# Inverting the delta-rule blocks: 32x32 diagonal blocks on VectorE over two partitions instead of 16x16, with fewer merge steps on TensorE

### What is the reference?

```python
def hybrid_layer(x, ...):
    h = rmsnorm(x, norm1_g)
    proj = h @ w_in                      # split into the inputs of four mixers
    o_a = gated_deltanet(...)            # 4 heads, chunks of 64
    o_b = moba_attention(...)            # 4 heads of 64
    o_c = mla_attention(...)             # 4 heads
    o_d = s5_ssm(...)                    # 16 groups, 64 states each
    x = x + jnp.concatenate([o_a, o_b, o_c, o_d], axis=-1) @ w_out
    h = rmsnorm(x, norm2_g)
    gate, val = jnp.split(causal_dwconv(h @ ffn_w_up, ffn_conv_w), 2, axis=-1)
    return x + (jax.nn.silu(gate) * val) @ ffn_w_down

# in gated_deltanet, for each head and chunk (c = 64):
lower = jnp.where(strict, beta[..., :, None] * kk * decay, 0.0)
tmat = lower + jnp.eye(c, dtype=f32)
sol = lax.linalg.triangular_solve(tmat, rhs, left_side=True, lower=True, unit_diagonal=True)
```

### Which lines change?

Diagonal blocks are 32x32 now, so merges of level 4 go: `m1.0.4`, `m1.1.4`, `m2.0.4` and `m2.1.4` leave the list. All other steps stay in their order. There are 64 blocks for 128 partitions; partition b has columns 0 to 15 of an inverse and partition 64 + b columns 16 to 31, both with the block's own coefficients. The two column halves go back in two transfers with rows of 16 elements. `z.1` goes, and `z.0` computes each group's 64 states in a strip of its own. Three weight slots over the delta rule's arrays are opened singly, two of them before its end. The first up group runs over k in halves, each behind its half of h2.

```diff
-BASE = 4
+BASE = 5
 SUBS = 1 << BASE
+SHARE = SUBS // 2
@@ PLAN
-uA! uB mk0:0-2 gv.1 mk0:2-3 z.0 mk0:3-8 mk0! mk1:0-1 z.1 mk1:1-5 m1.0.4 mk1:5-7 m2.0.4 m1.1.4 mk1:7-8 m1.0.5
-m2.1.4 mk1! horner.0 su cq:0-1 m1.1.5 cq:1-2 m2.0.5 cq! css:0-1 bu.0 yt.0 m2.1.5 css! bu.1 scan.0 guw.0
+uA! uB mk0:0-2 gv.1 mk0:2-3 z.0 mk0:3-8 mk0! mk1:0-1 mk1:1-5 mk1:5-7 mk1:7-8 m1.0.5
+mk1! horner.0 su cq:0-1 m1.1.5 cq:1-2 m2.0.5 cq! css:0-1 bu.0 yt.0 m2.1.5 css! bu.1 scan.0 guw.0
@@ slots
-            first.update({S_GDN + n: [(late_dve[p], MIXED) for p in range(PAIRS)] for n in range(3)})
+            first.update({S_GDN: [(kv_ps[0], NCH - 1)], S_GDN + 1: [(late_dve[0], MIXED), (kv_ps[1], NCH - 1)],
+                          S_GDN + 2: [(late_dve[1], MIXED)]})
@@ sync
-                        sp.dma_start(d16[CH * p:CH * p + CH].rearrange("b i n -> b (i n)"),
-                                     subs_dram[0, p].rearrange("b c j i -> (b c) (j i)")).then_inc(sub_there[p], 16)
+                        for e in range(2):
+                            at = CH * e + CH // 2 * p
+                            sp.dma_start(sub_l[at:at + CH // 2].rearrange("b j i -> b (j i)"),
+                                         subs_dram[0, p].rearrange("b c j i -> (b c) (j i)")).then_inc(sub_there[p], 16)
                     sp.wait_ge(sub_solved, 1)
-                    sp.dma_start(subs_dram[1].rearrange("p b c j i -> (p b c) (j i)"),
-                                 x16.rearrange("p i n -> p (i n)")).then_inc(sub_back, 16)
-                    sp.wait_ge(sub_back, 16)
+                    for e in range(2):
+                        sp.dma_start(subs_dram[1].rearrange("p b c i n -> (p b c) i n")[:, :, SHARE * e:SHARE * e + SHARE],
+                                     sub_x[CH * e:CH * e + CH]).then_inc(sub_back, 16)
+                    sp.wait_ge(sub_back, 32)
@@ tensor, z
-                        for m in range(ST // 2):
-                            s = ST // 2 * arg + m
-                            ins = mm(bank(6 + r, P, P * m).rearrange("p (b c) -> p b c", b=BLK), power[:, r, s, :],
-                                     utok[:, :, 32 * s:32 * s + 32])
+                        for s in range(ST):
+                            for g in range(2):
+                                at = NS * g
+                                out = bank(6 + r, BLK * GW, BLK * GW * s)[at:at + NS].rearrange("p (b c) -> p b c", b=BLK)
+                                ins = mm(out, power[:, r, s, at:at + NS],
+                                         utok[:, :, 2 * GW * s + GW * g:2 * GW * s + GW * g + GW])
@@ tensor, ffn
-            pe.wait_ge(h2_dve, 2)
-                            ins = mm(bank(6, WIN), ones[:], sqT[:, k], k == 0, k == KD - 1)
+                            ins = strips(bank(6, WIN), ones[:], sqT[:, k], k == 0, k == KD - 1)
+                        m, k = divmod(n, KD) if g else (n // 4 % 4, n // 16 * 4 + n % 4)
+                        if g == 0 and n % 16 == 0:
+                            pe.wait_ge(h2_dve, n // 16 + 1)
@@ vector, solve
                     for j in range(SUBS - 1):
-                        low, n = SUBS - 1 - j, j + 1
-                        link(dve.tensor_tensor(t16[:, 0:low, 0:n], d16[:, j, n:].unsqueeze(2).broadcast_to([P, low, n]),
-                                               x16[:, j, 0:n].unsqueeze(1).broadcast_to([P, low, n]), ALU.mult))
-                        ins = dve.tensor_tensor(x16[:, n:, 0:n], x16[:, n:, 0:n], t16[:, 0:low, 0:n], ALU.subtract)
+                        low, n, w = SUBS - 1 - j, j + 1, min(j + 1, SHARE)
+                        link(dve.tensor_tensor(sub_t[:, 0:low, 0:w], sub_l[:, j, n:].unsqueeze(2).broadcast_to([P, low, w]),
+                                               sub_x[:, j, 0:w].unsqueeze(1).broadcast_to([P, low, w]), ALU.mult))
+                        ins = dve.tensor_tensor(sub_x[:, n:, 0:w], sub_x[:, n:, 0:w], sub_t[:, 0:low, 0:w], ALU.subtract)
@@ vector, z
-                        z = bank(6 + zi).rearrange("p (s b c) -> p s b c", s=ST // 2, b=BLK)
-                        coef = bbd[:, bi, mine].rearrange("p s g c -> p s (g c)").unsqueeze(2).broadcast_to(
-                            [P, ST // 2, BLK, 2 * GW])
+                        z = bank(6 + zi).rearrange("p (s b c) -> p s b c", s=ST, b=BLK)
+                        coef = bbar[:, bi].unsqueeze(2).broadcast_to([P, ST, BLK, GW])
```

More of the change, by code:

```diff
@@ L303, in hybrid_core @@
         x2T = sb("x2T", [P, KD, WIN])
-        d16, x16, t16 = (att[:, SUBS * SUBS * n:SUBS * SUBS * (n + 1)].rearrange("p (i n) -> p i n", i=SUBS) for n in range(3))
+        sub_l = att[:, 0:SUBS * SUBS].rearrange("p (j i) -> p j i", j=SUBS)
+        sub_x = att[:, SUBS * SUBS:SUBS * (SUBS + SHARE)].rearrange("p (i n) -> p i n", i=SUBS)
+        sub_t = att[:, SUBS * (SUBS + SHARE):SUBS * (SUBS + 2 * SHARE)].rearrange("p (i n) -> p i n", i=SUBS)
         arena = sb("arena", [P, PAIRS * GDN + S5T + 4 * ST * WIN])
@@ L359, in hybrid_core @@
         prod = tmp.rearrange("p (m s t) -> p m s t", m=4, s=ST)
-        zprod = tmp[:, 0:4 * L].rearrange("p (m s b c) -> p m s b c", m=4, s=ST // 2, b=BLK)
+        zprod = tmp[:, 0:4 * L].rearrange("p (m s b c) -> p m s b c", m=4, s=ST, b=BLK)
         rotated = s5buf[:, 0:2 * ST * WIN].rearrange("p (r n) -> p r n", r=2)
@@ L891, in _ @@
                 elif step == "z":
[L893 to L900, removed]
-                    for r in range(2):
-                        for m in range(ST // 2):
-                            s = ST // 2 * arg + m
-                            ins = mm(bank(6 + r, P, P * m).rearrange("p (b c) -> p b c", b=BLK), power[:, r, s, :],
-                                     utok[:, :, 32 * s:32 * s + 32])
+                    for p in range(PAIRS):
+                        pe.wait_ge(pre_dve[p], ATT_DONE)
+                    pe.wait_ge(*used("uB"))
+                    pe.wait_ge(*used("lt3"))
+                    pe.wait_ge(*used("lt2"))
+                    for r in range(2):
+                        for s in range(ST):
[4 more added lines that the diff above has]
+                                         utok[:, :, 2 * GW * s + GW * g:2 * GW * s + GW * g + GW])
                     ins.then_inc(z_ps, 1)
@@ L908, in _ @@
                     if arg == 0:
-                        pe.wait_ge(z_used, 2)
+                        pe.wait_ge(z_used, 1)
                         pe.wait_ge(apart_ready, 4)
@@ L1015, in _ @@
                         pe.wait_ge(up_scaled, g - 1)
[L1016 to L1024, removed]
+                    for n in range(4 * KD):
+                        m, k = divmod(n, KD) if g else (n // 4 % 4, n // 16 * 4 + n % 4)
+                        if g == 0 and n % 16 == 0:
+                            pe.wait_ge(h2_dve, n // 16 + 1)
+                        first, last_ = (k == 0, k == KD - 1) if g else (n == 0, n == 4 * KD - 1)
+                        w = weights_at(u, L * k + P * m, P)
+                        if m in WHOLE and g:
+                            ins = mm(bank(4 + g % 2, WIDE, WIN * m), w, h2_flat[:, WIN * k:WIN * k + WIDE], first, last_)
+                        else:
+                            ins = strips(bank(4 + g % 2, WIN, WIN * m), w, h2T[:, k], first, last_)
                     ins.then_inc(up_done, 1)
@@ L1523, in _ @@
                 elif step == "solve":
-                    dve.wait_ge(sub_ones, 2)
+                    dve.wait_ge(sub_ones, 3)
                     for p in range(PAIRS):
-                        dve.wait_ge(sub_there[p], 16)
+                        dve.wait_ge(sub_there[p], 32)
                     for j in range(SUBS - 1):
-                        low, n = SUBS - 1 - j, j + 1
-                        link(dve.tensor_tensor(t16[:, 0:low, 0:n], d16[:, j, n:].unsqueeze(2).broadcast_to([P, low, n]),
-                                               x16[:, j, 0:n].unsqueeze(1).broadcast_to([P, low, n]), ALU.mult))
-                        ins = dve.tensor_tensor(x16[:, n:, 0:n], x16[:, n:, 0:n], t16[:, 0:low, 0:n], ALU.subtract)
+                        low, n, w = SUBS - 1 - j, j + 1, min(j + 1, SHARE)
+                        link(dve.tensor_tensor(sub_t[:, 0:low, 0:w], sub_l[:, j, n:].unsqueeze(2).broadcast_to([P, low, w]),
+                                               sub_x[:, j, 0:w].unsqueeze(1).broadcast_to([P, low, w]), ALU.mult))
+                        ins = dve.tensor_tensor(sub_x[:, n:, 0:w], sub_x[:, n:, 0:w], sub_t[:, 0:low, 0:w], ALU.subtract)
                         if j < SUBS - 2:
@@ L1575, in _ @@
                 elif step == "z":
[L1577 to L1580, removed]
+                    dve.wait_ge(z_ps, 1)
                     for m, (zi, bi) in enumerate(((0, 0), (1, 1), (0, 1), (1, 0))):
-                        z = bank(6 + zi).rearrange("p (s b c) -> p s b c", s=ST // 2, b=BLK)
-                        coef = bbd[:, bi, mine].rearrange("p s g c -> p s (g c)").unsqueeze(2).broadcast_to(
```

(21 more changed lines are left out.)

### Where does the old version spend its time?

One profiled execution on the slowest core, in us unless ns is written; L12 is line 12 of the kernel. 1 busy time (PEld: TensorE's weight loads), 2 busy tenths in 40 slices (PEclk: granted clock), 3 DMA queues, 4 the chain that ended last, 5 costly groups with the idle time before them and its releaser, 6 DMA issues.

```text
span 295.6 us, 7667 instructions; the slowest of 8 cores (287.2 to 295.6 us)
## 1 busy us (share of the span) xinstructions
PE 271.7 (92%) x3320; PEld 194.1 (66%) x3320; DVE 142.2 (48%) x370; ACT 102.6 (35%) x230; POOL 60.9 (21%) x126
## 2 busy tenths in 40 slices
PE   7699899999999999999999999875998999998992
PEld 2244434458778865689888567665887778785950
DVE  1988574976136567632484565412033233414151
ACT  2622458336550000142477944311131130311132
POOL 9510079992120200007521200000000000000000
PEclk9799999988999999999999999999979999999998
DMA  6999808173000002806339999799999999996001
GB/s 180 287 334 295 292 7 221 64 151 140 14 0 9 13 20 29 270 4 176 150 106 299 304 348 295 226 286 320 319 340 310 365 321 337 335 299 222 9 2 35
DMA packets 12209, 57.17 MB, mean 193 GB/s; under 512 B 6544, under 2 KB 6800, under 8 KB 8720
## 3 DMA queue, kind: packets, MB, share of 16 engines
q1 hardware_dynamic: 12176, 56.69, 61.5%
HBM read 56.16 MB, written 0.52 MB: 192 GB/s over the span
## 4 chain that ended last, share of the span: by engine, by line
PE 83%; DVE 6%; ACT 5%; issue 3%; DMA 1%; SPq 0%; DVEq 0%; ACTq 0%
PE ps L644 80%; PE ps L755 2%; DVE hT L1372 1%; DMA hT<-frame 1%; ACT arena L1092 1%; DVE magz L1662 1%; PE ps L718 1%; DVE gq L1334 1%; ACT L1060 0%; ACT L1145 0%; ACT L1095 0%; ACT magz L1304 0%; DVE arena L1566 0%; DVE s5w L1410 0%; DVE mok L1649 0%
## 5 line engine op out<-in xcount | busy, mean ns | idle before, releaser
L644 PE MATMUL ps<-hT,ring 128*64 128x66 f32 (+2 forms) x432 | 69.2, 337 | 5.4 <-DVE hT L1372 3.3
L644 PEld LDWEIGHTS ps<-hT,ring 128*64 128x64 f32 (+1 forms) x432 | 33.9, 154 | 36.0 <-issue 34.1
L644 PE MATMUL ps<-mok,arena 128*64 128x66 f32 (+1 forms) x672 | 30.3, 230 | 3.1 <-issue 3.1
L644 PEld LDWEIGHTS ps<-mok,arena 128*64 128x64 f32 (+1 forms) x672 | 29.1, 145 | 5.3 <-issue 4.6
L644 PE MATMUL ps<-ring,hT 128*128 128x256 f32 x128 | 31.0, 398 | 0.3 <-ACT arena L1126 0.3
L644 PEld LDWEIGHTS ps<-ring,hT 128*128 128x128 f32 x128 | 24.8, 198 | 5.3 <-issue 1.8
L1304 ACT ACTIVATE magz<-const,vec 128x64 f32<-128x64 f32 x44 | 11.7, 336 | 42.3 <-DVE const L1656 42.3
L1656 DVE TENSOR_TENSOR const<-ps,gate 128x264 f32<-128x264 f32 x11 | 4.8, 433 | 42.7 <-PE ps L644 33.6
L1662 DVE SCALAR_TENSOR_TENSOR magz<-const,vec,magz 128x64 f32<-128x64 f32 x88 | 18.2, 280 | 13.3 <-ACT magz L1304 13.3
L644 PEld LDWEIGHTS ps<-arena 128*64 128x64 f32 (+1 forms) x444 | 21.0, 146 | 5.4 <-issue 4.2
L644 PE MATMUL ps<-arena 128*64 128x64 f32 (+1 forms) x444 | 23.7, 234 | 0.4 <-ACT arena L1242 0.2
(11 more groups left out here) (302 smaller groups left out, 423.4 us busy)
## 6 DMA issues: line engine op xcount, KB each, us to landing
ring<-weights SPq DMA_DIRECT2D x11, 2048.0 KB, 15.7
arena<-weights SPq DMA_DIRECT2D x8, 2048.0 KB, 19.8
hT<-weights SPq DMA_DIRECT2D x2, 2048.0 KB, 18.6
hT<-frame SPq DMA_DIRECT2D x8, 256.0 KB, 6.1
ring<-weights SPq DMA_DIRECT2D x4, 512.0 KB, 11.1
rot<-weights SPq DMA_DIRECT2D x2, 1024.0 KB, 12.5
s5w<-weights SPq DMA_DIRECT2D x2, 1024.0 KB, 15.1
const<-constants SPq DMA_DIRECT2D x1, 1482.0 KB, 14.7
```

What stands on the lines that cost most here:

```text
L644: return pe.matmul(out, lhsT, rhs, start=start, stop=stop)
```

### How fast was the old version?

| | before |
|---|---|
| three timed runs | 298.96, 301.24 and 314.12 us, median 301.24 |
| the profiled execution | 297.41 us |
| its span, slowest core | 295.6 us (cores: 287.2 to 295.6) |
| PE busy | 271.7 us, 92% of the span |
| DVE busy | 142.2 us, 48% |
| chain that ended last | PE 83%, DVE 6%, ACT 5%, issue 3%, DMA 1% |
| stretch 110 to 150 us | PE busy 40.00 of 40.00 us, granted clock 1.00 |
| stretch 216 to 226 us, that has an idle time of 1.27 us | PE busy 8.73 of 10.00 us, granted clock 0.88 |
| PE's idle time ahead of the first up product (205.04 us) | 1.41 us, ended by DVE's write of h2 |
| `z.0` and `z.1` on PE | 16 matmuls each, 1.95 us each by the timeline |
| longest waits of PE from 200 to 285 us | issue 5.6 us in 5 pieces; DVE 1.4 us; none for a DMA |

### Faster or slower?

New time over old: 1.0526, so slower.

The kernel after takes 315.37 us (median of six; five lie between 314.09 and 316.36 us, the sixth is a stray of 1440 us), the kernel before 299.25 us. The ratio is 1.0526, with a 95% interval of 1.0457 to 1.0595: slower by 16 us.

What follows compares the result with a forecast made beforehand. The prediction took TensorE to bound the kernel where the change acts. It summed 6.5 us of wait at cq, 2 for the clock and 1.8 saved to 6.7 us more, and forecast 306.5 us, range 301 to 312.

Steps and rivals of the forecast that it cites:

- the waits: On TensorE: 8 us idle before the first pair's merge, then 6.5 us more at cq for unit 5's weights.
- the solve's length: On VectorE: 62 operations with 9,552 elements take 22.3 us, begun near 98.8 us and ending near 121.
- The write to DRAM: The solve's way out to DRAM, 1.74 us before, was estimated at 4 us in short rows.
- Unit 5: Weight load on the SyncE queue: issued near 129 us, landing 10.6 us later, near 139.5.
- the clock behind the waits: On TensorE behind the wait at cq: the granted clock falls, costing near 2 us more.
- The step that failed: At the FFN's start: halves and strips save some 1.8 us; slots opened earlier give nothing, as TensorE waits for no weights.

### Why the time rose by 16 us, and where the forecast was wrong

**The main cause** is one chain that had slack and lost it, for 10.3 of the 13.6 us that TensorE's end moved on the median core and 12.1 of the 16.4 us on the slowest. The substitution of 32x32 blocks on VectorE takes 22.4 us instead of 7.3. Its results then go to DRAM and back, and the SyncE queue issues the weights of unit 5 only behind them. TensorE, in its fixed order, stands 9.2 us before the merge and 6.8 us before `cq`, the projection that uses unit 5 (slowest core; over all eight 2.8 to 6.8 us). With the substitution cut to 8 of its 31 steps and all else left, both waits were gone and the kernel took 292.9 us instead of 315.4, 0.973 of the kernel before. With the solve and the level 4 merges of before, and the rest of the change kept, it took 302.2 us, the same as before.

**A part that is not the chain's** lies in the last third. In the profiled execution of the kernel after, every core runs 20 to 30 us between 241 and 290 us at a granted clock of 0.81, neither full nor half, and 224 equal matmuls take 11.39 us there and 9.85 outside. From the first down product to the last matmul it is 63.9 us on the median core, and 60.7 to 61.0 in the three variants of this kernel that have no such stretch: near 3 of the 16 us. One of the three, with the weight slots put back, has both waits in full, so the waits alone don't bring the stretch. Its four runs have a mean granted clock of 0.947 to 0.951, the five of the kernel after 0.929 to 0.940, which fits the stretch being in all five. Whether the change brings it is open: with the FFN's start alone changed, four cores ran 82 to 90 us at 0.81 in the profiled execution, and with all of the change but the 32x32 blocks none did.

**Right: the solve's length.** It was forecast from two sizes (0.18 us at 15 elements, 0.23 at 64) as 22.3 us ending near 121; it ended at 121.2. The operation on 256 elements took 0.43 us, as 0.155 us and 1.1 ns an element give. The Trainium skill, VectorE: DVE Perf Modes, section "The TRN2 errata", has (N + 151) / 0.96 ns for a float32 `tensor_tensor` addition. Estimated with that formula, 256 elements take 0.424 us; the trace agrees with 0.43 us for this multiplication.

**Right in kind, short in size: the waits.** Forecast were 8 us before the merge, behind which TensorE would be back where it was, and 6.5 us more at `cq`. The waits are 9.2 and 6.8 us on the slowest core, and TensorE came to the projections behind the merge 3.0 us later than before (134.0 us, before 131.1). The write to DRAM in rows of 16 elements took 5.3 us (121.23 to 126.55) where 4 was estimated; it has twice the bytes of before, 256 KB for 128. Unit 5 took 12.5 us to land where 10.6 was forecast. `cq` therefore began 9.8 us later (142.9 us; before at 133.1, two thirds into a 2.97 us row that began at 131.07), not 6.5. With unit 5 issued ahead, the second wait went and the time fell to 305.2 and 306.4 us; the median core was 5.7 us earlier at `mlaq`, the MLA query projection some 25 us behind `cq`.

**Right: the clock behind the waits.** Two microseconds were forecast. In the kernel after, busy time per stretch by engine (PE, PEld, DVE, ACT, POOL), then granted clock, DMA share and GB/s:
```profile
121.00:130.50 9.50, 0.33 (x1) 0.00 (x0) 5.72 (x10) 0.00 (x0) 0.00 (x0) 0.64 0.40 47
130.50:136.10 5.60, 5.51 (x104) 4.80 (x104) 0.69 (x1) 1.78 (x3) 0.00 (x0) 0.70 0.87 158
136.10:142.80 6.70, 0.00 (x0) 0.00 (x0) 0.00 (x0) 0.28 (x1) 5.31 (x25) 0.84 0.84 253
142.80:148.00 5.20, 5.14 (x72) 4.41 (x73) 0.00 (x0) 1.18 (x2) 1.11 (x7) 0.54 1.02 368
```
Behind the second wait the granted clock is 0.54, near the lower level of 1.2 GHz (0.5 of 2.4), and on this core the lateness grows from 9.8 us at `cq` to 12.1 us by 161.0 us (148.9 before). The Trainium skill, TensorE: Matmul & The Clock Gate, section "What's actually happening", says that the array's clock is halved after idleness and given back by work; the transposes of 1.92 and later 1.04 us agree.

**The step that failed** is the last one: that the FFN's start, with its first up product in halves and its norm row in strips, saves 1.8 us, and that weight slots opened earlier give nothing either way. Forecast were 6.5 us at `cq`, 2 for the clock and 1.8 back, 6.7 in all, which on the 299.25 us of the kernel before would be 306 us. On the slowest core it was 9.8, 2.3 and then 4.3 more, 16.4 in all; 2.1 of the 4.3 come before the first down product and 2.2 behind it. So of the 9.7 us that were missing, 6.1 lie in this last term and 3.3 in the wait at `cq`. TensorE waits for no weights in the FFN, which was right, but it idles in another way that was seen and not asked about, and the stretch at 0.81 was foreseen by nothing. The median core loses 5.7 us more while w_out runs and gets 2.4 us of it back by the end. With the slots alone on the kernel before, w_out up to the first up matmul took 32.1 us instead of 25.4 and the kernel 300.6 us, 1.0055 of before. With the FFN's halves and strips alone, first up to first down took 25.1 to 28.1 us on the four cores at a granted clock of 0.96 or more, instead of 20.7. On the median core it is 46.1 us from the first w_out matmul to the first down product before, and 49.8 to 52.2 in every kernel that changes either of the two. All of it but the 32x32 blocks comes to the time of before (302.2 us, ratio 1.003), where 3 to 4 us of gain had been counted.

What these idle times are can be read in part. Here are all of TensorE's pieces in the FFN's start of the kernel before, between one such idle time and the next:
```profile
206.86 4.75 PE L644 MATMUL ps<-mok,hT 128*64 128x66 f32 x103 [1.31 <-issue]
211.45 1.93 PE L644 MATMUL ps<-mov,ones 128*128 128x66 f32 x16
213.30 0.51 PE L644 MATMUL ps<-mok,rot 128*64 128x66 f32 x9
215.03 0.59 PE L644 MATMUL ps<-mok,rot 128*64 128x66 f32 x6 [1.22 <-issue]
```
103 + 16 + 9 = 128 matmul records, each with its weight load. In the kernel after, the idle times there end at
```profile
213.18 2.15 PE L651 MATMUL ps<-mix,ring 128*64 128x66 f32 x34 [3.48 <-issue]
...
229.25 0.35 PE L651 MATMUL ps<-mok,hT 128*64 128x66 f32 x5 [3.99 <-issue]
```
and a transfer of the queue named instruction falls into both of them, by the DMA view of the same core from 210 to 211 us and from 225.2 to 227 us (packets, MB, share of 16 engines):
```profile
q8 instruction: 1, 0.02, 5.7%
```
```profile
q8 instruction: 1, 0.02, 4.9%
```
The Trainium skill, Advanced Engine Details and Errata, section "ISA Cache", has lines of 16 KB with 256 instructions; 128 matmuls with 128 weight loads, and transfers of 0.02 MB, agree. Over the whole span the pages have, before and after,
```profile
q8 instruction: 26, 0.43, 0.6%
```
```profile
q8 instruction: 25, 0.41, 0.5%
```
and 6640 and 6480 records of matmuls and weight loads make 25.9 and 25.3 blocks of 256. In both kernels together TensorE stops 74 times for over 0.3 us in this way, on eight cores, and each time it goes on 0.9 to 1.7 us after such a transfer has ended. So TensorE waits there for its own code. That these loads are slower because weights crowd the DMA engines, and that strips of 0.033 us use up a block of code sooner than matmuls of 0.12 us, fits the runs and was not shown by any; the DMA share was 1.00 from 195 to 224 us before and 0.93 from 195 to 234 us after.

### What carries over to other kernels?

Work moved off the bounding engine must be followed to the next instruction that the engine's fixed order has waiting for it, and through every queue that the result passes: here a 22 us chain replaced some 6 us of merges, and a weight load that had nothing to do with it sat behind it in the same queue. Order the queue by need before moving the work: with the load issued ahead of the wait the median core was 5.7 us earlier at `mlaq`. Look at the granted clock of every stretch before a difference in time is put down to one cause. And look at the idle time that the profile calls issue before counting a shorter matmul as a gain, because in a stretch that streams weights at full rate a faster or earlier piece can be followed by a longer stop.

### What did the hardware show that was not expected?

TensorE's idle times called issue fall at steps of 128 matmul records. In sum they are 4.9 us on the mean core before, 7.6 after, 6.7 with the slots alone, 8.9 with the slots put back and 9.9 with all but the 32x32 blocks. A write of 256 KB to DRAM in two transfers with 16 elements (64 B) to a row took 5.3 us from the first issue to the end of the wait, where 128 KB in whole rows of 256 elements had taken 1.7 us. A single stop of TensorE cost more than its length: the wait at `cq` was 4.5 us on the median core, and with it gone that core came to `mlaq` 5.7 us earlier. The granted clock has a third level besides full and half, 0.81, which lasted up to 15.2 us at a time in the kernel after.
